# Half of two long runs of cache copies moved from the SyncE queue to the ScalarE queue

## The diff under test

The helper that issues one copy is moved ahead of the engine blocks and takes the engine as an argument. In the run over samples 2 to 6 of the middle cache (20 pieces) and in the run over samples 1 to 5 of the long cache (30 pieces), SyncE keeps every second piece. ScalarE issues the other 10 after its wait for the output projection's last matmul (`wo_ready`), ahead of the norm of layer 0's experts; and the other 15 after the last round of layer 0's experts, ahead of the norm that opens layer 1.

```diff
+        def move_from(eng, g, b, n):
+            views = []
+            ...
+            eng.dma_start(views[0], views[1]).then_inc(cache_copied, 16)
...
         @block.sync
             def move(g, b, n):
-                views = []
-                ...
-                sp.dma_start(views[0], views[1]).then_inc(cache_copied, 16)
+                move_from(sp, g, b, n)
...
             for b in range(2, 7):
-                for n in range(PIECES[1]):
+                for n in range(0, PIECES[1], 2):
                     move(1, b, n)
...
             for b in range(1, 6):
-                for n in range(IN_QKV, 16):
+                for n in range(IN_QKV, 16, 2):
                     move(2, b, n)
...
         # the ScalarE block
             dma(state_sum[0:NS * STATE], c_state_sum).then_inc(pool_landed, 16)
+            ac.wait_ge(wo_ready, KT)
+            for b in range(2, 7):
+                for n in range(1, PIECES[1], 2):
+                    move_from(ac, 1, b, n)
 
             for layer in range(LAYERS):
                 if layer:
                     norm_root(ac, 2, layer_added, 1)
...
                 else:
                     norm_root(ac, 1, wo_added, KT)
...
                 all_rounds(ac, layer, one_round)
+                if layer == 0:
+                    for b in range(1, 6):
+                        for n in range(IN_QKV + 1, 16, 2):
+                            move_from(ac, 2, b, n)
             ac.wait_ge(pool_sent, 32)
```

More of the change, by code:

```diff
@@ L319, in all_rounds @@
                 chain.leave(NP)
+        PIECES = (1, 4, 16)
+        moved = []
+        for src, out, n in zip(caches, kv_s, PIECES):
+            m = (src.shape[2] - 1) * 2 * D
+            moved.append([v[0].rearrange("b l w h e -> b (l w h e)")[:, at:at + m].rearrange("b (n x y) -> b n x y", n=n, x=16)
+                          for v, at in ((out, 0), (src, 2 * D))])
+        N_PIECES = NS * sum(PIECES)
+        IN_QKV = 10
+        def move_from(eng, g, b, n):
+            views = []
+            for v in moved[g]:
+                v = v[b] if isinstance(b, int) else v[ds(b, 1)].rearrange("a n x y -> (a n) x y")
+                views.append(v[n] if isinstance(n, int) else v[ds(n, 1)].rearrange("a x y -> (a x) y"))
+            eng.dma_start(views[0], views[1]).then_inc(cache_copied, 16)
         @block.sync
@@ L325, in _ @@
             sp.dma_start(x_tok[0:NS, 2, :], x_sample[:, 0, :]).then_inc(x_landed, 16)
[L328 to L333, removed]
-            def move(g, b, n):
-                views = []
-                for v in moved[g]:
-                    v = v[b] if isinstance(b, int) else v[ds(b, 1)].rearrange("a n x y -> (a n) x y")
-                    views.append(v[n] if isinstance(n, int) else v[ds(n, 1)].rearrange("a x y -> (a x) y"))
-                sp.dma_start(views[0], views[1]).then_inc(cache_copied, 16)
-            N_PIECES = NS * sum(PIECES)
-            IN_QKV = 10
+            def move(g, b, n):
+                move_from(sp, g, b, n)
             for c in range(3):
```

## The program it belongs to

```python
def attn_sample(u, bufs, ...):                 # layer 0, the 8 samples
    ...
    for g in range(N_DGROUPS):                 # caches of 128, 512 and 2048 positions
        k_ext = jnp.concatenate([buf[:, :, 0], k[:, :, g]], axis=1)
        v_ext = jnp.concatenate([buf[:, :, 1], v[:, :, g]], axis=1)
        ...
        new_kv.append(jnp.stack([k_ext[:, -buf_len:], v_ext[:, -buf_len:]], axis=2))

for i in range(DEPTH):
    # i == 0: attention, i == 1: pooling; then
    hp = moe_ffn(hp, ffn_norm[i], ...)         # rms_norm, router, 16 experts, top 2
    hs = moe_ffn(hs, ffn_norm[i], ...)
```

## The kernel as it stood

| what | value |
| --- | --- |
| time, median of 3 runs | 1272.0 us (1271.73 to 1274.61) |
| the profiled execution's own time | 1273.8 us |
| its span | 1272.0 us |
| TensorE matmul busy | 1142.9 us (90%) |
| ScalarE busy | 224.4 us (18%) |
| mean granted TensorE clock | 0.915 of full speed |
| SyncE's queue | 440.29 MB, 89.5% of the 16 DMA engines' span |
| ScalarE's queue | 3.13 MB, 1.0% |
| issues of the first long run on SyncE (with 4 copies ahead of the run) | 23 from 548.67 us on, 14.43 us |
| TensorE idle ahead of the matmuls with the up matrices (L1228), all 512 | 0.9 us, ended by the landing of an up matrix |

### One profiled run, no edit

One profiled execution on the slowest core, in us unless ns is written; L12 is line 12 of the kernel. 1 busy time (PEld: TensorE's weight loads), 2 busy tenths in 40 slices (PEclk: granted clock), 3 DMA queues, 4 the chain that ended last, 5 costly groups with the idle time before them and its releaser, 6 DMA issues.

```text
span 1272.0 us, 16186 instructions
## 1 busy us (share of the span) xinstructions
PE 1142.9 (90%) x5441; PEld 736.3 (58%) x5442; DVE 428.3 (34%) x843; ACT 224.4 (18%) x508; POOL 225.1 (18%) x484
## 2 busy tenths in 40 slices
PE   5999799999949899974999999999474999999998
PEld 2887688778822688863455455554353455545554
DVE  3356456755820466123111011112733111101113
ACT  1122122122110144111111111111001111111110
POOL 1014212411410122002022222210002022222210
PEclk9999899999957699975899999999665899999999
DMA  9999999999789988899999999999999699999996
GB/s 372 332 380 379 397 387 359 342 398 386 273 291 357 395 263 292 333 364 322 329 431 429 428 398 405 417 392 389 377 335 332 263 390 392 388 390 392 399 423 229
DMA packets 62931, 462.64 MB, mean 364 GB/s; under 512 B 12112, under 2 KB 20192, under 8 KB 47888
## 3 DMA queue, kind: packets, MB, share of 16 engines
q1 hardware_dynamic: 49136, 440.29, 89.5%
q0 software_dynamic: 5536, 18.88, 4.0%
q10 hardware_dynamic: 8232, 3.13, 1.0%
HBM read 455.19 MB, written 183.41 MB: 502 GB/s over the span
## 4 chain that ended last, share of the span: by engine, by line
PE 59%; DVE 7%; issue 3%; DMA 3%; ACT 1%; POOL 1%; ACTq 1%; POOLq 0%; DVEq 0%; SPq 0%
PE bank L1228 17%; PE bank L1214 11%; PE bank L1254 8%; PE bank L1203 5%; PE bank L1165 2%; PE bank L1097 2%; DMA region_a<-in_w_up_dram 2%; PE bank L1124 1%; PE bank L1132 1%; PE bank L1144 1%; PE bank L1175 1%; PE bank L285 1%; PE bank L1260 1%; PE bank L1104 1%; PE bank L1121 1%
## 5 line engine op out<-in xcount | busy, mean ns | idle before, releaser
L1053 PE MATMUL bank<-uT,ring_lo 128*128 128x264 f32 x1152 | 273.9, 392 | 8.5 <-DVE uT L298 6.0
L1053 PEld LDWEIGHTS bank<-uT,ring_lo 128*128 128x128 f32 x1152 | 218.0, 194 | 48.8 <-issue 9.7
L1214 PE MATMUL bank<-scratch 128*128 128x128 f32 (+1 forms) x768 | 149.3, 328 | 18.0 <-POOL scratch L568 18.0
L1214 PEld LDWEIGHTS bank<-scratch 128*128 128x128 f32 (+1 forms) x768 | 113.9, 204 | 50.6 <-POOL scratch L568 18.2
L783 DVE RECIPROCAL scratch<-scratch 128x264 f32<-128x264 f32 x48 | 86.5, 1802 | 112.0 <-ACT scratch L630 112.0
L1228 PE MATMUL bank<-ring_lo,scratch 128*64 128x512 f32 x512 | 117.5, 613 | 0.0
L1254 PE MATMUL bank<-ring_lo,scratch 128*64 128x512 f32 x512 | 113.4, 595 | 0.8 <-issue 0.8
L1228 PE MATMUL bank<-region_a,scratch 128*64 128x512 f32 x512 | 112.6, 592 | 0.9 <-DMA region_a<-in_w_up_dram 0.9
L959 DVE TENSOR_TENSOR scratch<-bank,scratch 128x512 f32<-128x512 f32 x16 | 11.1, 692 | 291.6 <-PE bank L1228 291.6
L553 POOL TENSOR_TENSOR small<-epsc 128x1 f32<-128x1 f32 x83 | 16.0, 195 | 387.4 <-PE bank L1260 334.8
L1228 PEld LDWEIGHTS bank<-region_a,scratch 128*64 128x64 f32 x512 | 37.0, 137 | 73.9 <-issue 73.9
(11 more groups left out here) (220 smaller groups left out, 1206.4 us busy)
## 6 DMA issues: line engine op xcount, KB each, us to landing
out_dram<-in_cache_kv_w_dram SPq DMA_DIRECT2D x128, 1023.5 KB, 18.0
ring_lo<-in_w_gate_dram SPq DMA_DIRECT2D x32, 2048.0 KB, 12.0
region_a<-in_w_up_dram SPq DMA_DIRECT2D x32, 2048.0 KB, 15.2
ring_lo<-in_w_down_dram SPq DMA_DIRECT2D x32, 2048.0 KB, 16.1
ring_lo<-in_w_qkv_dram SPq DMA_DIRECT2D x18, 2048.0 KB, 17.0
out_dram<-in_cache_kv_w_dram SPq DMA_DIRECT2D x32, 1022.0 KB, 33.2
ring_lo<-in_cache_kv_w_dram POOLq DMA_DIRECT2D x24, 512.0 KB, 10.4
ring_lo<-in_cache_kv_w_dram SPq DMA_DIRECT2D x6, 2048.0 KB, 13.8
```

Of the source, the lines that this page charges most:

```text
L1053: last = mm(z_bank[s % 4][:, 0:T], w[:, k, at:at + P], uT[:, k, :], start=(k == 0), stop=(k == KT - 1))
L1214: last = mm(bank[m // 4][:, m % 4 * P:(m % 4 + 1) * P], u_tok[0:sizes[b], b, m * P:(m + 1) * P], pick[0:sizes[b], b, :], start=(b == 0), s ...
```

## Forecast, written ahead of the run

A serial chain through ScalarE's squares and TensorE's sums, not transfers, was taken to bound the kernel. Delays of 6.2 and 5.8 us plus 2 x 2.85 us of clock, less 0.9, gave about 1289; predicted 1288 us, range 1280 to 1296.

## On the chip

Slower: a run takes 1.0% more time than it did.

| | before | after |
| --- | --- | --- |
| time, median | 1273.1 us (4 runs, 1271.73 to 1274.61) | 1285.55 us (4 runs, 1284.91 to 1289.4) |
| ratio after to before | | 1.0105, 95% interval 1.0084 to 1.0127 |
| span of the profiled execution | 1272.0 us | 1283.0 us |

The change made the kernel about 12.5 us slower. The queues did what the change says. Page of the kernel after, part 3: queue, packets, MB, share of 16 engines.

A forecast was written before the change was run, and what follows sets the result against it.

The forecast's parts named there:

- the chain from TensorE's last matmul over ScalarE's squares to TensorE's sums: At both places, this serial chain, continuing to root, reciprocal and router, bounds the kernel; the copies are needed only at the end.
- The price of an issue: At both places, each copy issue holds ScalarE 0.68 us, as SyncE's 22 issues in 14.93 us showed.
- The delays forecast: Squares some 6.2 us late behind ten issues at the first place; 5.8 us new behind fifteen at the second.
- The rivals: Issue only 0.5 us on ScalarE: 1280 to 1284 us; ScalarE's queue blocking under its copies: over 1295 us; no separate chances.
- 4.4 us of the second run of issues: Second place: of 10.2 us for fifteen issues, 4.4 us fit into the wait already ahead of the squares.
- The term of the clock: Sums of the norm at both places: after 8 us idle, TensorE runs them at 1.2 GHz, 2.85 us more each.
- The gain from the shorter backlog on SyncE's queue: SyncE's queue: it can give back only the 0.9 us that TensorE waited for an up matrix.
- The sum: Whole kernel: 6.2 + 5.8 + 2 x 2.85 = 17.7 us, about 17 us after the backlog's gain: 1289 us.
- the hidden part: Second place: 4.4 us of the fifteen issues' 10.2 us, covered by the wait already there.

## Afterwards

### Why the prediction was right, and where its terms were off

The main cause of the slowdown: ScalarE's 25 issues stand ahead of the squares of two norms, on the serial chain from one norm to the next stage. They delayed the squares by 6.25 us at the first place (10 issues ahead of the norm of layer 0's experts) and by 5.36 us at the second (15 issues ahead of the norm that opens layer 1), 11.6 of the 12.5 us. With 25 transfers of 4 KB issued at the same points and all copies left with SyncE, the kernel took 1285.4 us, as slow as the change (1285.55 us). With the same 25 copies issued by ScalarE behind the root of each norm, it took 1272.52 us, as fast as the kernel before (1273.34 us beside it). The rest of the loss is TensorE's lower clock in the sums behind the squares, less two short waits for matrices in layer 0's second expert pair that went; the division between delay and clock is read from traces and was not isolated by a run.

- That the chain from TensorE's last matmul over ScalarE's squares to TensorE's sums bounds the kernel at these places, and not the transfers: right. The copies issued behind the root of each norm needed medians of 62.6 and 74.7 us to land, and cost nothing.
- The price of an issue, 0.68 us taken from SyncE's row: right in kind, slightly high. That row was cut off at 22 issues by the window in which it was read; the whole run of before was 30 issues in 20.00 us, 0.67 each. ScalarE took 6.67 us for 10 and 9.84 us for 15, 0.67 and 0.66 each. The delays forecast were 6.2 us (the prediction's own figures give 6.3) and 5.8 us; measured were 6.25 and 5.36.
- The rivals: an issue did not cost 0.5 us or less, and ScalarE's queue did not block under its own copies, as 15 issues of 1 MB took 9.84 us and 15 of 4 KB took 10.08.
- That 4.4 us of the second run of issues would hide in the wait for the last addition: right. The 9.84 us of issues delayed the squares by 5.36. With the second place alone changed, the kernel took 1280.49 us, 7.2 us over before; with the first alone 1279.0 us, 5.7 over. The second has five issues more and does not cost them in full.
- The term of the clock was too large. Forecast: both sums at 1.2 GHz throughout, 2.85 us more each, 5.7 in all. Measured in the trace: 1.58 and 2.39 us, 4.0 in all, because the clock came back to 2.4 GHz while the sums were running. Three later steps of -0.66, -1.33 and +0.8 us bring the net to about 2.8 us. The last two are not clearly effects of the change: the sums of the third norm took 5.42 us also with the copies behind the roots, where nothing was late, and 6.67 us with the second place alone changed. "TensorE: Matmul & The Clock Gate" of the Trainium skill, section "What's actually happening", states two clocks, 1.2 and 2.4 GHz, with the slow one for an idle array; the trace agrees, with granted clocks of 0.50 and 1.00 in one-us stretches. That the clock holds over a gap as short as the 2.5 us of before did not hold everywhere: it fell behind a gap of 2.0 us in the kernel where TensorE ran 15 unused matmuls ahead of the sums (1283.17 us), and behind one of 2.5 us in the kernel with the first place alone changed.
- The gain from the shorter backlog on SyncE's queue, at most 0.9 us: too small, for it left out the delay itself. In the second expert pair TensorE lost not one wait for a matrix but two, 0.9 and 0.8 us. Both were there in the kernel with only the second place changed, 0.6 and 0.8 us. With the copies split over two queues but computation not delayed, the first went and the one of 0.8 us remained. With computation delayed and every copy still on SyncE's queue both went: when TensorE comes later, the matrices are in time. So the shorter backlog can account for the first alone, and the delay for both.
- The sum: 6.2 + 5.8 + 5.7 - 0.9 = 16.8 us was forecast as 1288 to 1289 us. By the traces it came to 6.25 + 5.36 + 2.8 - 1.8 = 12.6 us, and the medians differ by 12.45. The chain, the price and the hidden part were right; the miss of 4 us is the clock's term (2.8 us for 5.7) and the waits.

What the change could have brought is SyncE's time: it issued 13 copies in 8.66 us and not 23 in 14.43. But its next issue came only when TensorE had let go of a slot, so the time saved was idle time. Timeline of SyncE's issue queue, kernel before and kernel after:

```profile
618.85 0.90 SPq L395 DMA_DIRECT2D ring_lo<-in_w_gate_dram  x2
...
624.52 1.09 SPq L399 DMA_DIRECT2D ring_lo<-in_w_gate_dram  x2
```

"DMA: Bandwidth & Descriptors" of the Trainium skill, section "Issuing engines are not separate DMA queues", says that transfers started by several engines run on the same 16 DMA engines and that spreading them saves only the time of starting them. The trace agrees: with two queues in use the DMA engines were busy to 1.01 of their span between 555.8 and 624.5 us, at 355 GB/s; in the matching stretch of before, 557.3 to 626.0 us, it was 1.02 at 350 GB/s.

### What to carry to other kernels

Price an issue as an instruction of the engine that gives it: here about 0.65 us of ScalarE (0.64 to 0.73 in the traces), for 4 KB as for 1 MB. Before giving issues to a compute engine, find in its program order the instruction behind them and what released it; if it lies on the chain, the issues add their full length less the wait already there, and here some clock loss on TensorE, which waits with it. The same issues are free behind that instruction, where the engine waits anyway, but here they gained nothing either, as the engine relieved of them only waited.

### What was not expected of the hardware

- A gap of TensorE of 2.5 us ahead of the sums was followed by matmuls at 2.4 GHz in the kernel before (3.84 us, twice) and by slow ones in another kernel with the same code and the same gap at that place (5.53 us). With gaps of 2.0 and 2.3 us behind 6.7 us of dense matmuls they were slow too (5.53 us at both places). With no gap they took 3.57 us at both places, at a granted clock of 1.00. What decides between the two outcomes of a short gap stays open. It may be a part of the spread of single runs, 1275.77 to 1286.09 us in the kernel with 15 matmuls; this was not tested.
- The same sums of the third norm took 6.69 us before and 5.36 us after, though nothing near them was changed, and the up matmuls of the first expert pair behind them 15.34 and 16.57 us. The kernel with the copies behind the roots, as fast as before, shows 5.42 and 16.59. In the account of a change, 1 to 2 us of such drift on each side have to be expected.
